# The seam between the last expert and the per-layer embedding, reordered in a two-layer encoder trunk

## The diff under test

- The last expert's down weights are loaded and multiplied by column halves: four steps of 256 rows by 512 columns for the left half, then four for the right. The left half of `ye` is scaled after the fourth step; its two return products stand on TensorE between the sixth and seventh step; the first four transposes of PLE stand after the eighth.
- PLE's tiles are transposed after multiplication by the gain alone. The reciprocal root is no longer applied to the rows but is the scale of the sigmoid that evicts the gate products. Squares and roots come after the tile's transposes are evicted.
- The gate products of tile 0 begin with its left half; each later tile's transposes stand inside the tile before it, after the step that `ahead` names.
- In the routing, tile 5 is normalised before the first top-8 pass, and the last pass leaves out its replacement.
- A semaphore that TensorE waited on for zeroed padding is gone, and its place is taken by `s_ple`.

```diff
--- before.py
+++ after.py
@@ -438,7 +438,7 @@
         s_pick = sem("s_pick")
         s_pickt = sem("s_pickt")
         s_idx = sem("s_idx")
-        s_blank = sem("s_blank")
+        s_ple = sem("s_ple")
         s_ga = sem("s_ga")
         s_sil = sem("s_sil")
         s_hid = sem("s_hid")
@@ -697,7 +697,7 @@
                         rows_out(e, s, (2 * E_HEAD + s) % RING)
                 for s in range(KT):
                     sp.wait_ge(s_lo, l * SPL + (S_E + E_TAIL + s - RING + 1 + RAW))
-                    rows_out(NE - 1, s, (E_TAIL + s) % RING)
+                    fetch((E_TAIL + s) % RING, wd_f, l * (NE * FF) + (NE - 1) * FF + s % 4 * 256, 2, s // 4 * 512, 512)
                 def load_pg(j):
 
                     sp.wait_ge(s_lo, l * SPL + (S_P + j - RING + 1 + RAW))
@@ -845,7 +845,7 @@
                 load_gain(norm_ple[bass.ds(l, 1), :])
                 for v in (*xeT, *hidT):
                     nc.gpsimd.memset(v[:, :, CAP:128].bitcast(F32), 0.0)
-                pool.drain().then_inc(s_blank, 1)
+                pool.drain()
                 stored(l * 2 + 1)
                 for t in range(NT):
                     wait(s_h2[t], l * 16 + 16)
@@ -1335,30 +1335,34 @@
                     expert_act(e, False)
                 expert_act(NE - 2, True)
                 for s in range(KT):
-                    if s == KT - 1:
-                        act.wait_ge(s_sca, l * 256 + 240)
-                        y_out(S_E + E_TAIL + s + 1 + SPLIT, 2, gateT[:, NE - 1:NE])
+                    if s in (3, 7):
+                        c = s // 4
+                        if c == 0:
+                            act.wait_ge(s_sca, l * 256 + 240)
+                        act.wait_ge(s_used, l * SPL + (S_E + E_TAIL + s + 1 + SPLIT))
+                        A(ye[:, c * 512:(c + 1) * 512], PS[0:CAP, 2 + c, :], ACT.Copy,
+                          scale=gateT[:, NE - 1:NE]).then_inc(s_y, 1)
                     e_next(0, E_TAIL + s)
 
-
                 warm(ACT.Sqrt)
-                for t in range(NBK):
-                    act.wait_ge(s_taken, l * (P_DVE + NBK) + P_DVE + t + 1)
-                    norm_square(l, T_N2, t)
-                    root(t)
                 for t in range(NT):
                     norm_hi(l, T_N2, t)
-                    if t + 2 < NT:
-                        act.wait_ge(s_xin[t + 2], (2 * l + 3) * 16)
-                        norm_square(l, T_N2, t + 2)
-                        root(t + 2)
+                    if t < NBK:
+                        act.wait_ge(s_taken, l * (P_DVE + NBK) + P_DVE + t + 1)
+                    else:
+                        act.wait_ge(s_xin[t], (2 * l + 3) * 16)
+                    A(gsig[:, 2 * (t % 2):2 * (t % 2) + 2, :].rearrange("p a n -> p (a n)"), rows[:, t, :], ACT.Square,
+                      scale=1.0 / 32, accum_out=ms[:, t:t + 1])
+                    root(t)
 
                 def gate(c, t):
 
                     accumulated(act, l * CPL + (C_P + c), l * SPL + (S_P + 4 * c + 3), t)
-                    if c == 1:
+                    if c == 0:
+                        act.wait_ge(s_ple, l * 2 + 2)
+                    else:
                         act.wait_ge(s_ed, l * ADPL + (AD_P + t + 1) + 6)
-                    A(gsig[:, t, :], PS[:, t, :], ACT.Sigmoid).then_inc(s_ea, 1)
+                    A(gsig[:, t, :], PS[:, t, :], ACT.Sigmoid, scale=rs[:, t:t + 1]).then_inc(s_ea, 1)
 
                 def p_gate_hi(n):
 
@@ -1881,8 +1885,9 @@
                     dve.drain()
                     V.max_index(ix, v, left)
                     dve.drain()
-                    V.match_replace(left, v, left, -1.0)
-                    dve.drain()
+                    if r < 7:
+                        V.match_replace(left, v, left, -1.0)
+                        dve.drain()
 
                 for t in range(5):
                     norm1(t)
@@ -1895,8 +1900,8 @@
                 for h in range(2):
                     V.tensor_copy(scores[32 * h:32 * h + NE, :], PS[0:NE, 3, h * DEC:(h + 1) * DEC])
                 dve.drain()
+                normalise(l * 3 + 1, l * 18 + 6, 5, h2b[:, 5, :])
                 best_eight(0, 32 + NE)
-                normalise(l * 3 + 1, l * 18 + 6, 5, h2b[:, 5, :])
                 best_eight(1, 32 + NE)
                 o_lo(10)
                 best_eight(2, 32 + NE)
@@ -1936,14 +1941,22 @@
                     t_lo(l * TPL + (T_E + c), xeT[1][:, k, 0:CAP], tbank(c, 4, CAP), xeT[0][:, k, 0:CAP])
                 for n in range(2, 4):
                     lo(l * SPL + (S_E + n), n, 1024, RING)
-                def add_back(t):
+                def add_back(t, c):
 
                     dve.wait_ge(s_xin[t], (2 * l + 3) * 16)
-                    for c in range(2):
-                        dve.wait_ge(s_unit, l * (2 * (NT - 1) + 2 * NBK) + 2 * (NT - 1) + 2 * t + c + 1)
-                        r = rows[:, t, c * 512:(c + 1) * 512]
-                        m = V.tensor_tensor(r, r, PS[:, 2 * t + c, :], ALU.add)
-                    m.then_inc(s_taken, 1)
+                    dve.wait_ge(s_unit, l * (2 * (NT - 1) + 2 * NBK) + 2 * (NT - 1) + 2 * c + t + 1)
+                    r = rows[:, t, c * 512:(c + 1) * 512]
+                    m = V.tensor_tensor(r, r, PS[:, 2 * t + c, :], ALU.add)
+                    if c == 1:
+                        m.then_inc(s_taken, 1)
+                    dve.drain()
+
+                def weighted(t, c0=0):
+
+                    if t >= 2:
+                        dve.wait_ge(s_xin[t], (2 * l + 3) * 16)
+                        dve.wait_ge(s_tp, l * TPL + (T_N2 + 2 * t - 2))
+                    return V.tensor_tensor(xnb[:, t % 2, c0:], rows[:, t, c0:], gain[:, c0:], ALU.mult)
 
                 def x_lo(j, c, bank):
 
@@ -2000,18 +2013,30 @@
                     expert_dve(e, False)
                 expert_dve(NE - 2, True)
                 for s in range(KT):
-                    if s == KT - 1:
-                        add_back(0)
+                    if s == KT - 2:
+                        dve.wait_ge(s_gain, (l * 3 + 2) * 16)
+                        add_back(0, 0)
+                        V.tensor_tensor(xnb[:, 0, 0:512], rows[:, 0, 0:512], gain[:, 0:512], ALU.mult).then_inc(s_ple, 1)
+                        add_back(1, 0)
                     lo(l * SPL + (S_E + E_TAIL + s + 4), E_TAIL + s + 4, 1024, RING)
 
-                for t in range(1, NBK):
-                    add_back(t)
-                norm_out(l, 2, 0)
-                norm_out(l, 2, 1)
-                for t in range(NT):
-                    norm_lo(l, T_N2, t)
-                    if t + 2 < NT:
-                        norm_out(l, 2, t + 2)
+                def half_lo(t, c):
+
+                    k, s = slice(4 * c, 4 * c + 4), slice(t * 128, (t + 1) * 128)
+                    t_lo(l * TPL + (T_N2 + 2 * t + c), hT[1][:, k, s], tbank(c), hT[0][:, k, s])
+
+                half_lo(0, 0)
+                add_back(0, 1)
+                weighted(0, 512).then_inc(s_xn, 1)
+                add_back(1, 1)
+                half_lo(0, 1)
+                weighted(1).then_inc(s_xn, 1)
+                for t in range(2, NT):
+                    weighted(t).then_inc(s_xn, 1)
+                    norm_lo(l, T_N2, t - 1)
+                norm_lo(l, T_N2, NT - 1)
+                dve.wait_ge(s_sq, l * 18 + 18)
+                V.reciprocal(rs[:, 0:NT], ms[:, 0:NT]).then_inc(s_ple, 1)
 
                 def gated(c, t):
 
@@ -2528,7 +2553,6 @@
                         m.then_inc(s_used, 1)
 
                 pe.wait_ge(s_pp1, l * P_ACT + P_ACT)
-                pe.wait_ge(s_blank, l + 1)
                 def t_evicted(j):
 
                     return s_tlo, l * TLL + j + (1 - 12 + 2)
@@ -2588,9 +2612,20 @@
                     expert_pe(e, False, False)
                 expert_pe(NE - 2, False, True)
                 pe.wait_ge(*t_evicted(T_E + 4 * NE - 2))
-                row_steps(0, E_TAIL, 0, 4, 2, hidT)
+                def last_down(s, n):
+
+                    for s in range(s, s + n):
+                        pe.wait_ge(s_lo, l * SPL + (S_E + E_TAIL + s + 1 + RAW))
+                        w = [cols(x_[s % SPLIT], 2, 512) for x_ in (whi, wlo)]
+                        for k in range(2):
+                            kk = 2 * (s % 4) + k
+                            m = product(PS[:, 2 + s // 4, :], (hidT[0][:, kk, :], hidT[1][:, kk, :]),
+                                        (w[0][:, k, :], w[1][:, k, :]), kk == 0, kk == KT - 1)
+                        m.then_inc(s_used, 1)
+
+                last_down(0, 2)
                 pe.wait_ge(*t_evicted(T_E + 4 * NE - 1))
-                row_steps(0, E_TAIL, 4, 4, 2, hidT)
+                last_down(2, 4)
 
                 def back(t, c):
 
@@ -2598,9 +2633,19 @@
                     nc.tensor.matmul(PS[:, 2 * t + c, :], hot[:, t * 128:(t + 1) * 128], ye[:, c * 512:(c + 1) * 512],
                                      start=True, stop=True).then_inc(s_unit, 1)
 
```

(36 more changed lines are left out.)

## The program it belongs to

```python
def rmsnorm(x, g):
    return x * lax.rsqrt(jnp.mean(x * x, axis=-1, keepdims=True) + NORM_EPS) * g

def expert_choice_ffn(h, w_router, wg, wu, wd):
    hf = h.reshape(N, D)
    aff = jax.nn.softmax(hf @ w_router, axis=-1)
    cap = max(1, EC_CAPACITY * N // N_EXPERTS)
    gate, idx = lax.top_k(aff.T, cap)
    xe = hf[idx]
    hid = jax.nn.silu(jnp.einsum('ecd,edf->ecf', xe, wg)) * jnp.einsum('ecd,edf->ecf', xe, wu)
    ye = jnp.einsum('ecf,efd->ecd', hid, wd) * gate[..., None]
    return jnp.zeros_like(hf).at[idx.reshape(-1)].add(ye.reshape(-1, D))

for i in range(DEPTH):                     # DEPTH = 2
    ...
    x = x + expert_choice_ffn(rmsnorm(x, norm_ffn[i]), w_router[i], w_gate_e[i], w_up_e[i], w_down_e[i])
    x = x + jax.nn.sigmoid(rmsnorm(x, norm_ple[i]) @ w_ple_gate[i]) * (p[i] @ w_ple_proj[i])
```

## Baseline

| what | value |
|---|---|
| median of 3 runs (lowest, highest) | 2774.63 us (2773.74, 2775.2) |
| the profiled execution: its time, its span | 2776.47 us, 2774.4 us |
| TensorE matmul busy, share of the span | 2707.8 us, 98% |
| VectorE, ScalarE, GpSimd busy | 2002.8, 1613.8, 364.4 us |
| granted TensorE clock, mean | 0.991 of full speed |
| 2600 to 2660 us (experts, second layer): TensorE busy; bytes moved | 60.00 of 60.00 us; 394 GB/s |
| 2684.8 to 2692.2 us (seam, second layer): TensorE busy; clock | 3.75 of 7.40 us; 1.00 |
| 2692.2 to 2698 us: TensorE busy; clock | 5.12 of 5.80 us; 0.53 |

### Profiler output for the unedited kernel

One profiled execution on the slowest core, in us unless ns is written; L12 is line 12 of the kernel. 1 busy time (PEld: TensorE's weight loads), 2 busy tenths in 40 slices (PEclk: granted clock), 3 DMA queues, 4 the chain that ended last, 5 costly groups with the idle time before them and its releaser, 6 DMA issues.

```text
span 2774.4 us, 46936 instructions
## 1 busy us (share of the span) xinstructions
PE 2707.8 (98%) x16720; PEld 2318.8 (84%) x16720; DVE 2002.8 (72%) x2633; ACT 1613.8 (58%) x2313; POOL 364.4 (13%) x311
## 2 busy tenths in 40 slices
PE   8999999999899999999999999999998999999998
PEld 8998888888788888887899988888886888888877
DVE  4138884676589999999541488755856999999985
ACT  4323345353588888888442333453535888888875
POOL 1021000034101111111010300000431111111110
PEclk9999999999999999999999999999999999999999
DMA  6112133265699999999330221222747999999981
GB/s 199 39 49 76 54 86 88 61 215 186 219 351 391 392 392 391 392 390 345 121 101 26 65 73 54 82 80 80 225 163 249 366 392 393 392 392 392 392 318 54
DMA packets 277045, 605.20 MB, mean 218 GB/s; under 512 B 20093, under 2 KB 140957, under 8 KB 276769
## 3 DMA queue, kind: packets, MB, share of 16 engines
q1 hardware_dynamic: 264928, 564.01, 55.7%
q0 software_dynamic: 11968, 39.15, 5.6%
HBM read 546.45 MB, written 56.62 MB: 217 GB/s over the span
## 4 chain that ended last, share of the span: by engine, by line
PE 78%; issue 13%; DVE 6%; DVEq 1%; ACT 1%; DMA 1%; POOLq 0%; POOL 0%; SPq 0%; ACTq 0%
PE PS L2097 20%; PE PS L2099 20%; PE PS L2098 20%; PE PS L2126 12%; PE PS L2077 1%; DVE flo L1446 1%; PE PS L2554 1%; PE PS L2545 1%; DVE rA L1573 1%; PE PS L2387 1%; DVE s L1563 1%; PE PS L2341 0%; PE PS L2255 0%; DMA xe<-h_rows,idxT 0%; PE PS L2306 0%
## 5 line engine op out<-in xcount | busy, mean ns | idle before, releaser
L1441 DVE TENSOR_TENSOR wlo<-raw,whi 128x1024 fp32r<-128x1024 f32 (+2 forms) x872 | 1031.3, 1218 | 339.2 <-ACT whi L911 316.8
L911 ACT ACTIVATE whi<-raw 128x1024 fp32r<-128x1024 f32 (+2 forms) x872 | 897.4, 1047 | 360.1 <-PE PS L2099 347.1
L2126 PE MATMUL PS<-hT,fhi 128*128 128x512 f32 (+1 forms) x2048 | 452.0, 343 | 3.0 <-DVE flo L1446 1.3
L2097 PE MATMUL PS<-whi,xeT 128*128 128x512 f32 x1024 | 401.8, 392 | 2.8 <-DVE xeT L1451 2.8
L2098 PE MATMUL PS<-wlo,xeT 128*128 128x512 f32 x1024 | 400.8, 391 | 0.0
L2099 PE MATMUL PS<-whi,xeT 128*128 128x512 f32 x1024 | 400.4, 391 | 0.0
L2097 PE MATMUL PS<-whi,hT 128*128 128x432 f32 (+1 forms) x960 | 361.6, 377 | 1.7 <-DVE hT L1451 1.4
L2099 PE MATMUL PS<-whi,hT 128*128 128x432 f32 (+1 forms) x960 | 356.8, 372 | 0.0
L2098 PE MATMUL PS<-wlo,hT 128*128 128x432 f32 (+1 forms) x960 | 356.7, 372 | 0.0
L2126 PEld LDWEIGHTS PS<-hT,fhi 128*128 128x128 f32 x2048 | 316.9, 189 | 47.5 <-issue 3.5
L2126 PE MATMUL PS<-hT,flo 128*128 128x512 f32 (+1 forms) x1024 | 264.9, 340 | 0.0
(11 more groups left out here) (321 smaller groups left out, 3582.6 us busy)
## 6 DMA issues: line engine op xcount, KB each, us to landing
raw<-in_w_gate_e SPq DMA_DIRECT2D x256, 512.0 KB, 9.4
raw<-in_w_up_e SPq DMA_DIRECT2D x256, 512.0 KB, 8.2
raw<-in_w_down_e SPq DMA_DIRECT2D x256, 512.0 KB, 8.0
raw<-in_w_in SPq DMA_DIRECT2D x64, 512.0 KB, 4.4
raw<-in_w_in SPq DMA_DIRECT2D x48, 432.0 KB, 4.4
gate_logits<-raw SPq DMA_DIRECT2D x32, 384.0 KB, 2.7
gate_logits<-fout SPq DMA_DIRECT2D x32, 384.0 KB, 2.7
gates<-gate_logits SPq DMA_DIRECT2D x32, 384.0 KB, 5.1
```

Of the source, the lines that this page charges most:

```text
L911: A(whi[slot % SPLIT][:, 0:w], raw[slot][:, 0:w], ACT.Copy).then_inc(s_hi, 1)
L1441: V.tensor_tensor(wlo[j % SPLIT][:, 0:w], raw[j % slots][:, 0:w], whi[j % SPLIT][:, 0:w].bitcast(F32), ALU.subtract).then_inc(s_lo, 1)
L2097: nc.tensor.matmul(out, x[0], w[0], start=first, stop=False)
L2126: m = nc.tensor.matmul(PS[:, bb, 0:(t1 - t0) * 128], w[wn], x[xn](t0, t1), start=first and p == 0, stop=last and p == 2)
```

## A guess before measuring

TensorE was taken to set the time nearly everywhere, the change acting at two waits per layer. 2 x 1 us plus 2.3 us from routing gave 4.3 us less, 2770.3 us, 8 times in 10 within 2764.5 to 2776.

## Timing with the edit

Run time stayed within half a per cent, up by 0.36%.

| | before | after |
|---|---|---|
| median (lowest to highest) | 2774.18 us (2772.43 to 2775.25), 8 runs | 2783.55 us (2781.82 to 2786.39), 8 runs |
| the profiled execution, its span | 2776.47 us, 2774.4 us | 2786.39 us, 2784.2 us |
| TensorE matmul busy | 2707.8 us | 2706.9 us |

The ratio is 1.0036, 95% interval 1.0025 to 1.0047: slower, by 9.4 us in the medians. TensorE's work did not grow; its idle time did. The profiled executions lie 2.3 us (before) and 2.8 us (after) above these medians, so differences between the two traces are nearly those of the medians.

What follows compares the result with a forecast made beforehand.

Steps and rivals of the forecast that it cites:

- The routing gain: In the routing: earlier normalisation ends a 1.20 us first-layer wait, the dropped replacement saves 0.40 us per layer; about 2.3 us.
- The first gate product: PLE's first gate product after the last expert product: expected some 4 us earlier by the rows, before give-backs.
- that chain: Between last expert and first gate product: through `ye`, add, square, root, normalise and transposes; most of 11.75 us.
- as forecast (1.8): Two left return products, about half of 3.70 us, move ahead, so the expert's end comes some 1.8 us later.
- the seam: The stretch from last expert product to first gate product, 11.75 us before; about 1 us per layer expected to be kept.
- most of this would be given back in tiles 0 to 2: PLE's first tiles: transposes inside tiles 0 and 1 (about 1.7 us) and reload waits consume most of the gain.
- about 1 us gain per layer: What remains per layer of the earlier first gate product after waits in tiles 0 to 2.
- The last scatter and the reload of tile 2: Two dates said not to move: GpSimd's scatter waits for rows until 2689.26, tile 2's reload lands near 2699.28 us.
- the change removes square, root and reciprocal from that chain: Between last expert and first gate product: these steps drop out, helping the first gate product come some 4 us earlier.
- the rest of the sum: The forecast total: 2 x 1 us kept after the last expert product plus 2.3 us in routing, 4.3 us.
- The forecast strongest way to the slower side: Reload waits idle TensorE between tiles 0, 1, 2, costing 3 us more per layer than gained; near 2778 us; slower 0.06.

## Looking back

### Why the prediction was wrong

The forecast was 2770.3 us, within 2764.5 to 2776; the kernel took 2783.55 against 2774.18 before. The main cause: in each layer TensorE waits 4.35 and 4.33 us at the start of the second column half of the PLE gate product, for the high and low parts of that half's weights, which ScalarE and VectorE make only after the first half's sigmoids; the change starts those sigmoids 4.4 us later relative to TensorE. With these weight parts put between the sigmoids, and nothing else altered, the changed kernel went from 2783.55 to 2771.03 us. With the sigmoids alone held back by 4.87 us, the kernel before went from 2774.41 to 2786.21 us.

**The routing gain, said to be 2.3 us, was right.** From the copied scores to the first gathered rows it measured 28.01 - 26.41 = 1.60 us less in the first layer and 27.28 - 26.36 = 0.92 in the second, 2.5 us in all.

**The first gate product, said to come 4 us earlier, came 4.7 and 6.6 us earlier** after the gathered rows. The mechanism held: square, root and reciprocal are gone from that chain, and tile 0 starts on its left half. From the last expert product to the first gate product the two layers took 6.4 and 6.6 us less. Two return products (1.98 us) now stand before that expert product, and in the first layer it came 1.7 us later, as forecast (1.8). The second layer's extra is outside the seam: there the last expert product began 550.55 us after the gathered rows in both traces. The expert stage's first 18 us ran at a granted clock of 0.84 after and 0.75 before, which is worth an estimated 0.09 x 18 = 1.6 us.

**That most of this would be given back in tiles 0 to 2 was right, but more was given back than forecast.** Leaving out the new wait at its end, the first column half grew by 10.76 - 4.35 = 6.4 us in the first layer and 10.04 - 4.33 = 5.7 in the second, so the seam lost 1.7 us in the first layer and gained 0.9 in the second, where about 1 us gain per layer was forecast; without the 1.6 us of clock just named, the second lost 0.7. Tile 1 waited 2.12 and 2.17 us for its split behind the reload of tile 2, as argued, and part of its products ran 0.43 instead of 0.23 us apart. The last scatter and the reload of tile 2, said not to move, did: counted from the gathered rows they came 1.1 and 0.9 us later in the first layer, 2.9 and 2.0 us earlier in the second. This part is not the same in every trace: with the weight parts between the sigmoids, tile 1 waited 0.79 and 1.60 us, and its products ran at full clock. Whether that edit or the execution made this difference is not shown.

**The step that failed is "the change removes square, root and reciprocal from that chain", taken as the end of the account.** They were not removed from the kernel but moved onto another chain, which the prediction did not follow: its sum had no term for the start of the second column half. The reciprocal root is now the scale of the sigmoid, so no first-half sigmoid can start until all six roots are there, the last of them after the last tile's transposes are evicted. The two parts of the delay can be read and were separated. Transposes: the last tile's began 2734.09 - 2722.29 = 11.80 us before TensorE wanted the second half, and after the change 2737.89 - 2728.82 = 9.07 (the last product before the wait starts at 2737.66 and takes 0.23), so 2.7 us less. Roots: between the end of that tile's evictions and the table load there was nothing before, and 1.7 us after (2730.55 to 2732.24). The sum, 4.4 us, agrees with the wait of 4.33. With the roots put ahead of the evictions the wait fell to 2.65 us and the kernel took 2777.51 us; with the last transposes put ahead of tile 4 it fell to 1.63 us and the kernel took 2774.19 us. With the wait gone, in the kernel that has the weight parts between the sigmoids, the rest of the sum came out nearly as forecast: 3.4 us below the kernel before (95% interval about 0.3 to 5.3), where 4.3 were expected.

**What the profile of before had shown.** The second half's first low part began at 2732.81 us and the product that needs it at 2734.09, with no wait on the product's line: two engines met with no slack. A sign of it was on the weight load of that product, which had stood idle for 0.27 us in the first layer and 0.29 in the second until VectorE's low part was there; the list of waits of the products themselves has nothing at that place. The prediction went by the waits of the products at the seam and in the routing. The Trainium skill, "Trainium Architecture — The Big Picture", section "Inside one NeuronCore", says that each engine has its own instruction stream and meets the others only at semaphores. The runs agree: the weight parts needed nothing from the sigmoids and moved the time by 12.5 us through their place in the stream alone.

**Each microsecond of this wait cost more than one, by what stands behind it.** The times alone do not settle this: two waits of 9.4 us in all cost 11.8 us in the kernel before with its sigmoids held, with an interval of 8.0 to 16.6. With the weight parts between the sigmoids two waits of 8.7 us went and the time fell by 12.5 us, but not all of that need be the waits': in the two traces the first column half, its last wait left out, also differed by 3.1 and 2.4 us, through tile 1's wait and slow products. The products behind the wait do show it: behind 4.33 us idle the granted clock was 0.58 and seven products took 3.10 us, against 1.6 at 0.23 us each. Behind 1.63 us they ran 0.23 us apart in both layers; behind 2.65 us so did those of one layer, while in the other eight products stood 0.43 us apart. The Trainium skill, "TensorE: Matmul & The Clock Gate", section "Part 1: The HAM clock gate", says that TensorE runs at half rate after idling and at full rate after sustained work. The trace agrees, with 0.43 and 0.23 us between the same products.

The forecast strongest way to the slower side, waits between tiles 0, 1 and 2 from the reload, did occur in part (3.1 us of waits in tiles 1 and 2 of each layer) but was not the main cause: with tile 1 still waiting 0.79 and 1.60 us and tile 2 0.97 and 0.98 us, the kernel with the weight parts moved took 2771.03 us.

### What to carry to other kernels

When work is taken off a critical chain, find the chain it lands on and ask by how much that one was early; a product that starts with no wait right behind its operand's conversion has no slack to give, and the idle time of its weight load can show it. Where one engine's stream holds both evictions and the conversion of the next weights, put each conversion as early as its buffers allow, between the evictions, so that a late eviction does not hold TensorE. If a scale is applied at eviction instead of before, the eviction inherits every wait of that scale.

### What the runs showed of the hardware

In the kernel before with its sigmoids held by a wait on TensorE, the sigmoid's table load ran during that wait (2729.48, first sigmoid at 2735.63), so that its 1.28 us cost nothing; in the changed kernel it came only after the reciprocal and was paid in full, with the first sigmoid 0.02 us after its end (2733.54 after 2732.24 + 1.28). The Trainium skill, "ScalarE: Activation LUTs", section "What ACT_TABLE_LOAD costs", gives about 1283 ns for the load and about 1380 ns more for a drain. The load took as long here. No time for a drain shows: in the kernel before the last eviction ends at 2724.01, the load begins at 2724.03, and the first sigmoid at 2725.32.
